# Order of weight splits and sums of squares at the norm seams of a two-layer diffusion backbone

**Profiler page.** One profiled execution on the slowest core, in us unless ns is written; L12 is line 12 of the kernel. 1 busy time (PEld: TensorE's weight loads), 2 busy tenths in 40 slices (PEclk: granted clock), 3 DMA queues, 4 the chain that ended last, 5 costly groups with the idle time before them and its releaser, 6 DMA issues. The chain is left out here.

```text
span 2917.0 us, 40368 instructions
## 1 busy us (share of the span) xinstructions
PE 2763.1 (95%) x16562; PEld 2640.3 (91%) x16562; DVE 1312.0 (45%) x2132; ACT 815.2 (28%) x1273; POOL 763.3 (26%) x336
## 2 busy tenths in 40 slices
PE   6997887999999999999899997899999999999997
PEld 5997677999999999999899996569999999999996
DVE  6698986743222222222557513545432222222225
ACT  5113665251111111111542232542511111111113
POOL 1572123531111111111322222334311111111113
PEclk9998999999999999999999998999999999999998
DMA  6443101411111111110325434324111111111101
GB/s 245 162 152 101 23 16 66 173 58 44 43 43 43 43 43 43 43 43 18 110 99 201 149 116 165 127 80 150 58 44 43 43 43 43 43 43 43 43 0 65
DMA packets 57724, 227.13 MB, mean 78 GB/s; under 512 B 7376, under 2 KB 17296, under 8 KB 47120
## 3 DMA queue, kind: packets, MB, share of 16 engines
q1 hardware_dynamic: 56032, 225.12, 21.8%
q10 hardware_dynamic: 1584, 0.51, 0.1%
HBM read 191.52 MB, written 29.88 MB: 76 GB/s over the span
## 5 line engine op out<-in xcount | busy, mean ns | idle before, releaser
L219 PE MATMUL ps<-hh,wi_hi 128*128 128x384 f32 x2112 | 707.2, 335 | 0.0
L221 PE MATMUL ps<-hh,wi_lo 128*128 128x384 f32 x2112 | 705.5, 334 | 0.0
L220 PE MATMUL ps<-hl,wi_hi 128*128 128x384 f32 x2112 | 705.4, 334 | 0.0
L1328 DVE TENSOR_TENSOR hid<-ps,hid 128x384 f32<-128x384 f32 x132 | 73.6, 558 | 987.2 <-ACT hid L1034 987.2
L219 PEld LDWEIGHTS ps<-hh,wi_hi 128*128 128x128 f32 x2112 | 396.4, 188 | 0.8
L220 PEld LDWEIGHTS ps<-hl,wi_hi 128*128 128x128 f32 x2112 | 396.4, 188 | 0.8
L221 PEld LDWEIGHTS ps<-hh,wi_lo 128*128 128x128 f32 x2112 | 396.4, 188 | 0.0
L1034 ACT ACTIVATE hid<-ps 128x384 f32<-128x384 f32 x132 | 64.9, 492 | 1126.3 <-PE ps L221 1126.3
L1162 POOL TENSOR_TENSOR wi_lo<-raw_in,wi_hi 128x2048 fp32r<-128x2048 f32 x44 | 203.0, 4614 | 648.4 <-ACT wi_hi L1024 648.3
L1339 DVE SCALAR_TENSOR_TENSOR x<-ps,mod,x 128x128 f32<-128x128 f32 (+1 forms) x704 | 327.1, 512 | 78.4 <-PE ps L221 74.2
L219 PE MATMUL ps<-hid_hi,wo_hi 128*128 128x384 f32 x1056 | 354.6, 336 | 2.8 <-DVE x L1339 2.7
(11 more groups left out here) (294 smaller groups left out, 4581.3 us busy)
## 6 DMA issues: line engine op xcount, KB each, us to landing
raw_in<-in_w_ffn_in_dram SPq DMA_DIRECT2D x44, 1024.0 KB, 4.8
wmt<-in_w_mod_t_dram SPq DMA_DIRECT2D x56, 512.0 KB, 3.5
raw_out<-in_w_ffn_out_dram SPq DMA_DIRECT2D x22, 1024.0 KB, 4.8
gla_spill<-turn SPq DMA_DIRECT2D x24, 576.0 KB, 2.9
oraw<-in_w_in_odd_dram SPq DMA_DIRECT2D x24, 512.0 KB, 4.7
wmt_odd<-in_w_mod_t_dram SPq DMA_DIRECT2D x24, 512.0 KB, 4.6
x<-in_x_dram SPq DMA_DIRECT2D x8, 1152.0 KB, 9.2
wm<-in_w_mod_dram SPq DMA_DIRECT2D x16, 512.0 KB, 11.0
```

The source lines that it names most:

```text
L219: pe.matmul(acc, w_hi, in_hi, start=first, stop=False)
L220: pe.matmul(acc, w_hi, in_lo, start=False, stop=False)
L221: return pe.matmul(acc, w_lo, in_hi, start=False, stop=last)
L1328: dve.tensor_tensor(hid[:, t], ps[:, 2 * t + 1, 0:CW], hid[:, t], ALU.mult).then_inc(hid_done, 1)
```

**Timings so far.**

| what | value |
|---|---|
| the profiled execution's own time | 2919.1 us |
| its span | 2917.0 us |
| TensorE busy | 2763.1 us (95%) |
| POOL busy | 763.3 us (26%) |
| ScalarE busy | 815.2 us (28%) |
| mean granted TensorE clock | 0.981 |
| TensorE's waits for POOL's sums at the end of layers | 14.4 us, 5 times |
| TensorE's waits for POOL's sums in the middle of layers | 9.1 us, 4 times |
| one addition on POOL, 128x384 | 1.02 us in the median |
| a split on POOL, 128x2048 / 128x1024 | 4.6 / 2.4 us |
| a table load of ScalarE | 1.28 us |

**Computes.**

```python
def rmsnorm(x, g):
    xf = x.astype(F32)
    y = xf * lax.rsqrt(jnp.mean(xf * xf, axis=-1, keepdims=True) + EPS)
    return (y * g.astype(F32)).astype(x.dtype)
...
    for l in range(DEPTH):
        hp = modulate(rmsnorm(xp, norm1_g[l]), m_ctx[0], m_ctx[1])
        ...
        xp = xp + m_ctx[2] * out_p
        xs = xs + m_lat[2] * out_s
        hp = modulate(rmsnorm(xp, norm2_g[l]), m_ctx[3], m_ctx[4])
        hs = modulate(rmsnorm(xs, norm2_g[l]), m_lat[3], m_lat[4])
        xp = xp + m_ctx[5] * swiglu(hp, w_ffn_in[l], w_ffn_out[l])
        xs = xs + m_lat[5] * swiglu(hs, w_ffn_in[l], w_ffn_out[l])
    y_prompt = rmsnorm(xp, final_g)
    y_sample = rmsnorm(xs, final_g)
```

**Change tried.** In the middle of a layer, POOL's second split of the first feed-forward weights moves from ahead of chunk 0's last additions to behind them, and TensorE's wait for it moves from the first to the second block that follows. At the end of layer 0, POOL's second split of the projection weights moves behind chunk 2's additions, and TensorE's matmul of mean 2 moves from ahead of the projection blocks of chunk 0 to between them. At the final norm, the last two squares of chunk 2 are no longer added by POOL: TensorE multiplies them by the ones itself, in the same accumulation. There, ScalarE squares six tiles of chunk 2, not four, before the logarithm of chunk 1, and the last two between that logarithm and the exponential.

```diff
-        def __init__(self, sem, k, tag, offset, order, n, layer=None, shift=None):
+        def __init__(self, sem, k, tag, offset, order, n, layer=None, shift=None, direct=0):
...
         def total(self, pool, ft, c):
             e, a = self.place[ft, c]
-            if a is None:
+            if a is None or (ft, c) in self.order[len(self.order) - self.direct:]:
                 return
...
         def mean(self, pe, c, bank):
-            pe.wait_ge(self.summed, self.adds[c])
-            pe.matmul(bank, ones[:], self.stat[:, c], start=True, stop=True).then_inc(self.averaged, 1)
+            direct = [v for v in self.order[len(self.order) - self.direct:] if v[1] == c]
+            pe.wait_ge(self.summed, self.adds[c] - len(direct))
+            mm = pe.matmul(bank, ones[:], self.stat[:, c], start=True, stop=not direct)
+            for v in direct:
+                e, a = self.place[v]
+                pe.wait_ge(self.squared, e + 1)
+                mm = pe.matmul(bank, ones[:], self.sq[a % 2][:], start=False, stop=v == direct[-1])
+            mm.then_inc(self.averaged, 1)
...
                     block(-1, c)
                     if c == 0:
-                        self.norm.mean(pe, 2, mean_bank)
                         pe.wait_ge(self.norm.logged, 2)
                     for m in range(2):
+                        if c == 0 and m == 1:
+                            self.norm.mean(pe, 2, mean_bank)
                         pe.wait_ge(self.w_low, m + 1)
...
-                tail = Seam(sem, k, "end", W0 + 4 * WB, closing, 4)
+                tail = Seam(sem, k, "end", W0 + 4 * WB, closing, 4, direct=2)
...
-                for ft in range(4):
+                for ft in range(6):
                     square_final(2, ft)
-                tail.root(act, 1, end_bank[1])
-                for ft in range(4, KT):
+                tail.logarithm(act, 1, end_bank[1])
+                for ft in range(6, KT):
                     square_final(2, ft)
+                tail.power(act, 1)
                 tail.root(act, 2, end_bank[2])
...
-                pool.wait_ge(multiplied, NC * LAST)
-                split_in(0, 1)
                 for c in range(NC):
                     norm.total(pool, LAST, c)
                     norm.total(pool, LAST + 1, c)
+                    if c == 0:
+                        pool.wait_ge(multiplied, NC * LAST)
+                        split_in(0, 1)
...
                 if odd is not None:
                     odd.split(pool, 0)
-                    odd.split(pool, 1)
                 for ft in range(KT):
                     tail.total(pool, ft, 2)
+                if odd is not None:
+                    odd.split(pool, 1)
...
                 norm.mean(pe, 1, mean_bank[1])
-                pe.wait_ge(win_low, 2)
+                pe.wait_ge(win_low, 1)
                 pe.wait_ge(norm.logged, 1)
...
                 norm.mean(pe, 2, mean_bank[2])
+                pe.wait_ge(win_low, 2)
                 pe.wait_ge(norm.logged, 2)
```

More of the change, by code:

```diff
@@ L224, in build @@
     class Seam:
-        def __init__(self, sem, k, tag, offset, order, n, layer=None, shift=None):
-            self.order, self.n, self.layer, self.shift = order, n, layer, shift
+        def __init__(self, sem, k, tag, offset, order, n, layer=None, shift=None, direct=0):
+            self.order, self.n, self.layer, self.shift, self.direct = order, n, layer, shift, direct
             k = f"{k}_{tag}"
@@ L264, in mean, with logarithm, power @@
         def mean(self, pe, c, bank):
-            pe.wait_ge(self.summed, self.adds[c])
-            pe.matmul(bank, ones[:], self.stat[:, c], start=True, stop=True).then_inc(self.averaged, 1)
+            direct = [v for v in self.order[len(self.order) - self.direct:] if v[1] == c]
[6 more added lines that the diff above has]
+            mm.then_inc(self.averaged, 1)
         def root(self, act, c, bank):
+            self.logarithm(act, c, bank)
+            self.power(act, c)
+        def logarithm(self, act, c, bank):
             act.wait_ge(self.averaged, c + 1)
             act.activation(self.stat[:, c], bank, ACT.Ln, bias=eps[:], scale=1.0 / D).then_inc(self.logged, 1)
+        def power(self, act, c):
             act.wait_ge(self.logged, c + 1)
```

**After the run.** Run time stayed within half a per cent, down by 0.28%.

The kernel with the change takes 2912.88 us (median of 12 runs, 2910.82 to 2914.31). The kernel before, on the same chips, takes 2920.9 us (median of 12 runs, 2917.63 to 2925.02, but for one slow run of 3472.14 us that the ratio leaves out). The ratio is 0.9972, 95% interval 0.9964 to 0.9980: about 8 us faster, 5.8 to 10.5 us by the interval. The profiled execution took 2910.82 us, its span is 2908.7 us.

A forecast was written before the change was run, and what follows sets the result against it. TensorE, busy 95% of the span, bounds the kernel, so only its idle time at the seams can be won. Gains of 7, 4, 0 and 2.6 sum to 13.6 us, less 1.5 us for the clock: 2907.2 us, range 2902.5 to 2912.

The forecast's parts named there:

- the price of the clock: TensorE's waits before the second means become 3.7 and 3.3 us and may lower its clock; 1.5 us taken off.
- End of layer 0: End of layer 0: a projection block ahead of the mean, a split behind POOL's additions; gain 7 us, half clock included.
- Middle of layer 1: Split moves behind the additions, first mean starts about 4.5 us earlier, second mean follows ScalarE's root; gain 4 us.
- Middle of layer 0: First wait (1.47 us) goes, second mean's wait grows as much, since it hangs on ScalarE's root; gain 0.
- Final norm: Last root ends about 3 us earlier, VectorE's sixteen scalings run back to back and end 2.6 us earlier; gain 2.6 us.
- The strongest way to the other side: Both longer waits bring half clock, and the late split delays the projection's weight loads past their use, eating the gain: 2922 us.

**Why the prediction was right in direction and too large in size.**

The main cause of the outcome: the kernel is 8.0 us faster (2912.9 us against 2920.9 us) because about 13 us of stalls at three seams went, and 5.5 us of that came back as half clock, since the reordered middles leave TensorE idle for 4.0 us ahead of the second mean. With 20 useless matmuls put into that idle time the two stretches from there to the end of the feed-forward got 2.82 and 2.64 us shorter. (All stretches are cut at the same instructions in every trace.) The forecast was 2907.2 us with a range of 2902.5 to 2912; the time lies 0.9 us outside.

- **The step that failed: the price of the clock.** The prediction saw that the waits ahead of the second means would grow, to 3.7 and 3.3 us, said that they "may lower its clock", and took off 1.5 us for it. They grew to 4.00 and 3.97 us, the granted clock behind them fell to 0.52 in layer 0, and the two cost 5.46 us. A full price stood in the trace of before: behind a wait of 4.88 us the mean took 1.62 us instead of 0.88, and the stretch of 6 us that followed had a granted clock of 0.65 and 24 matmuls where 36 fit. By these figures one loss is 0.74 us of the mean and 12 matmuls of 0.17 us, together 2.8 us (an estimate), and two are 5.6 us. The 1.5 us taken off are little more than a quarter of that: a middle between two outcomes, neither of which is 1.5 us. With 5.5 us in its place the sum gives 2911.2 us, which still lies in the range. The 1.7 us up to the measured 2912.9 us are nearly all the base: the forecast started from 2919.3 us, and the kernel before took 2920.9 us when it ran beside the change. As a gain, 12.1 us was forecast, 7.3 to 16.8 us by the range, and 8.0 us measured; that the time fell just outside the range is in part this spread.
- **End of layer 0, 7 us forecast: 6.8 us measured** (81.02 to 74.25 us). The second block waits for the late split as forecast, 1.70 us. What carries most of it is the place of the mean on TensorE's list: with POOL's split alone put back the stretch was 0.33 us longer (6.44 us gained), with the mean alone put back 3.91 us longer (2.86 us gained). The two gains do not add up, as both shorten the same wait. Moving the mean puts a block of 4.1 us into the wait and so also spares the half clock; the mean behind a wait of 4.95 us ran at half clock, behind one of 2.85 us at full clock.
- **Middle of layer 1, 4 us forecast ahead of the clock's share: 3.3 us measured** (from where TensorE comes free for the first mean to the second mean, 21.17 to 17.89 us). The root came early as forecast. The missing 0.75 us is VectorE: its first six scalings took 2.81 us, not 2.06, and an addition that POOL made later than before, behind the split, ran at their start (2046.55 us against 2046.61). That the addition is the reason is read from the trace and not tested. After the clock's share the stretch won only 0.65 us.
- **Middle of layer 0, 0 forecast: -0.2 us, and 2.8 us for the clock.** The reading that the second mean hangs on ScalarE's root and not on the split was right: it came 17.30 us behind the point where TensorE was free for the first mean, and before 17.13 us behind it. The last link of that chain went unseen: the mean starts when one addition of POOL ends, which took 5.49 us beside VectorE's work. At the 1.02 us of an addition alone it would have ended at 600.34 us, ahead of the 600.95 us at which TensorE came free, so the slow addition may account for the whole wait of 4.00 us; this is an estimate, and no run took the addition out of VectorE's way. A removed wait of 1.5 us became a longer wait elsewhere, and the longer wait cost more than the two short ones had. With the old order in both middles the stretch of layer 0 was 3.04 us shorter and that of layer 1 0.47 us longer; the total time (ratio to before 0.9970 against 0.9972) was too noisy to show the difference.
- **Final norm, 2.6 us forecast: 3.1 us measured, but for other shares.** ScalarE's new order gives 2.0 us (36.58 us with the old one, at full clock). The remaining 1.0 us is that TensorE ran at half clock for a while around the mean of chunk 1 in the trace of before (granted 0.72 over 6 us) and did not in the seven others, one of which has the old final norm too. So that part is more likely luck of one trace than an effect of the change; the runs do not settle it. TensorE's own sums of the last two squares, which the forecast counted in, give nothing: without them the stretch was 34.55 us, as with them, because the last logarithm waits for a table load of 1.28 us on ScalarE.
- **The strongest way to the other side** named half clock behind both longer waits and late weight loads, and 2922 us. The first half came true in full and was worth 5.5 us, not a loss of the whole gain; no weight came late: no wait of TensorE for the projection's weights shows but the 1.70 us for the split.

In the middle of layer 0, TensorE's clock went to its lower level, 1.2 GHz for 2.4 GHz, late in the idle time of 4.0 us (granted 1.00 up to 604 us, 0.60 in the next microsecond, 0.50 behind it) and came back at 611 us, while the engine worked. With the 20 extra matmuls in the idle time it stayed at 1.00. The Trainium skill, page "TensorE: Matmul & The Clock Gate", section "What's actually happening", says: "the default state is throttled, and activity releases the throttle." The two traces agree. The length of the idle time alone does not decide, though: in the run in which POOL added all squares of the final norm and ScalarE kept its new order, the last mean stood behind an idle time of 4.12 us and ran at full clock.

VectorE and POOL took longer where both worked at once: an addition of POOL took 5.49 us beside VectorE's scalings of the middles and 1.02 us alone, and eight final scalings took 7.27 us beside POOL's additions and 4.32 us without them, in the run with the old final norm. The Trainium skill, page "GPSIMD Engine Reference", section "Specifications", says that POOL shares its SBUF interfaces with VectorE and contends with VectorE instructions that have two SBUF inputs; these scalings read two tiles, and the traces agree.

**What to carry to other kernels.**

A wait on the bounding engine is worth its length only if what follows is not held by a second chain; trace that chain before counting, since two short waits merged into one long one can cost more than they did apart (2.8 us more in layer 0). Follow the chain to its last link: here that was an addition of 1 us that took 5.5 us beside another engine. When a change lengthens an idle gap of TensorE, take the price of a clock drop from a gap of that size in the same trace, and give the forecast two outcomes, not an average. Forecast a gain and its range, too, since the base moved by 1.6 us between two sets of runs. To hide a wait, move independent work of the waiting engine into it first (6.4 us alone here); reordering the engine that is waited for was worth 2.9 us alone, and 0.3 us once the other was done.

**What the runs showed of the hardware that was not expected.**

All ten second means that waited 3.94 to 4.01 us, in both layers of five kernels, ran at half clock (1.62 us each); those of the middles that waited 0.32 to 2.31 us, and the one at the end of layer 0 that waited 2.85 us, ran at full clock. A single length does not divide the two. The last mean of the final norm, behind 4.12 us in one run, ran at full clock. In the kernel before, the clock was at 0.50 from 1442 us on, 2.2 us into a wait of 7.30 us at the end of layer 0; in the run with the old final norm it was still at 1.00 at 2902 us, 4.6 us into a wait of 6.34 us. And short waits were not always safe: at the end of layer 0 waits of 0.8 and 1.7 us, with a mean of 0.9 us between them, were followed by half clock in two traces (granted 0.82 and 0.86 over 6 us, 1.55 and 1.58 us lost) and not in three others, the trace of the change among them. The same instructions can thus cost 1.6 us more or less, which no list of waits shows.

Twenty useless matmuls in each of the two middles made their stretches shorter by 5.5 us in all, and the whole kernel not slower (0.9963 of before against 0.9972; the intervals overlap).
